# K, V and the first two Q blocks of a decoder trunk advance together over k

**Trace summary.** One profiled execution on the slowest core, in us unless ns is written; L12 is line 12 of the kernel. 1 busy time (PEld: TensorE's weight loads), 2 busy tenths in 40 slices (PEclk: granted clock), 3 DMA queues, 4 the chain that ended last, 5 costly groups with the idle time before them and its releaser, 6 DMA issues.

```text
span 334.9 us, 5929 instructions; the slowest of 8 cores (331.7 to 334.9 us)
## 1 busy us (share of the span) xinstructions
PE 326.9 (98%) x2643; PEld 318.4 (95%) x2643; DVE 68.7 (21%) x197; ACT 54.3 (16%) x158; POOL 6.6 (2%) x17
## 2 busy tenths in 40 slices
PE   6899999999999999999999999999999999999995
PEld 5689897999999999999999999999999999999995
DVE  0611591401011211100111111662112110000100
ACT  1324343002011111111111111612111110000000
POOL 0000300010000000000000000000000000000000
PEclk9799999999999999999999999999999999999999
DMA  6999999999999999997777787669998988900000
GB/s 146 370 313 333 331 278 338 340 156 120 325 345 349 338 347 345 335 312 254 261 266 265 269 262 270 230 230 300 290 273 303 286 273 327 295 15 16 2 16 18
DMA packets 14633, 84.94 MB, mean 254 GB/s; under 512 B 2208, under 2 KB 3632, under 8 KB 4752
## 3 DMA queue, kind: packets, MB, share of 16 engines
q1 hardware_dynamic: 14192, 84.14, 78.6%
q0 software_dynamic: 272, 0.39, 0.4%
q10 hardware_dynamic: 144, 0.03, 0.1%
HBM read 83.79 MB, written 0.93 MB: 253 GB/s over the span
## 4 chain that ended last, share of the span: by engine, by line
PE 96%; DMA 2%; SPq 0%; DVE 0%; ACT 0%; issue 0%; DVEq 0%
PE acc L367 92%; DMA residual<-in_x_cols 2%; PE acc L457 1%; PE acc L496 1%; PE acc L482 1%; PE acc L581 0%; PE acc L385 0%; PE acc L509 0%; PE acc L429 0%; PE acc L442 0%; PE acc L474 0%; SPq L306 0%; PE acc L413 0%; ACT acts L658 0%; PE acc L489 0%; PE acc L420 0%
## 5 line engine op out<-in xcount | busy, mean ns | idle before, releaser
L367 PE MATMUL acc<-acts,w_raw 128*128 128x148 f32 (+3 forms) x1312 | 166.9, 289 | 3.0 <-ACT acts L658 3.0
L367 PEld LDWEIGHTS acc<-acts,w_raw 128*128 128x128 f32 x1312 | 162.6, 191 | 7.5 <-issue 4.1
L367 PE MATMUL acc<-hidden,w_raw 128*128 128x148 f32 (+1 forms) x1024 | 122.4, 282 | 0.0
L367 PEld LDWEIGHTS acc<-hidden,w_raw 128*128 128x128 f32 x1024 | 122.2, 190 | 0.0
L1016 DVE TENSOR_SCALAR s_sb<-acc 128x296 f32<-128x296 f32 (+1 forms) x32 | 14.1, 449 | 89.6 <-PE acc L367 85.1
L827 ACT ACTIVATE hidden<-s_sb 128x296 f32<-128x296 f32 (+1 forms) x32 | 13.7, 437 | 97.9 <-DVE s_sb L1016 97.9
L1023 DVE TENSOR_TENSOR t_sb<-acc,rs 128x148 f32<-128x148 f32 (+1 forms) x16 | 4.9, 304 | 104.4 <-PE acc L367 104.4
L367 PE MATMUL acc<-mix,w_raw 128*128 128x148 f32 x128 | 16.3, 289 | 0.0
L367 PEld LDWEIGHTS acc<-mix,w_raw 128*128 128x128 f32 x128 | 16.2, 190 | 0.0
L658 ACT ACTIVATE acts<-residual,params 128x148 f32<-128x148 f32 (+2 forms) x20 | 7.8, 428 | 35.1 <-DVE residual L989 20.4
L768 ACT ACTIVATE pool_h<-residual,params 128x4 f32<-128x4 f32 x8 | 2.4, 298 | 56.4 <-DVE residual L1025 56.4
(11 more groups left out here) (125 smaller groups left out, 104.7 us busy)
## 6 DMA issues: line engine op xcount, KB each, us to landing
w_raw<-in_stream SPq DMA_DIRECT2D x77, 1024.0 KB, 8.8
residual<-in_x_cols SPq DMA_DIRECT2D x4, 276.0 KB, 8.4
out_y_cols<-residual SPq DMA_DIRECT2D x4, 132.0 KB, 2.4
w_raw<-in_stream SPq DMA_DIRECT2D x2, 256.0 KB, 7.2
w_raw<-in_stream SPq DMA_DIRECT2D x1, 512.0 KB, 8.9
masks<-in_masks SPq DMA_DIRECT2D x1, 266.0 KB, 15.6
const<-in_const SPq DMA_DIRECT2D x1, 192.0 KB, 10.5
out_pool_new<-tail POOLq DMA_DIRECT2D x1, 76.0 KB, 5.0
```

The costliest lines, as they stand in the source:

```text
L367: ins_ = nc.tensor.matmul(acc[:, bank, c0:c0 + n], w, x, start=first, stop=last)
```

**Starting point.**

- Median of 3 runs: 336.12 us (335.48 to 361.53)
- Profiled execution, its own time: 336.8 us
- Its span, slowest core: 334.9 us (cores: 331.7 to 334.9)
- TensorE matmul busy: 326.9 us (98%)
- VectorE, ScalarE, GpSimd busy: 68.7, 54.3, 6.6 us
- Share of the ending chain on TensorE: 96%
- HBM read: 83.79 MB

**Reference program.**

```python
def rmsnorm(x, g):
    xf = x.astype(jnp.float32)
    y = xf * lax.rsqrt(jnp.mean(xf * xf, axis=-1, keepdims=True) + EPS)
    return (y * g.astype(jnp.float32)).astype(x.dtype)

# layer 0 (even)
h = rmsnorm(x, norm_mix[0])                      # 1024 channels
z = h @ w_in_even[0]                             # 1024 x 2304
xa, gc, gb, q, k, v = jnp.split(z, SPLITS, -1)   # 512, 512, 512, 512, 128, 128
ya = short_conv(xa, gc, gb, ...)                 # gated, causal, width 3
q, k = rmsnorm(q per head), rmsnorm(k per head)
yb = attention(q, k, v)                          # 8 heads of 64, 2 kv heads, window 128, sinks
x = x + concat([ya, yb]) @ w_out_even[0]
x = x + square(relu(rmsnorm(x) @ w_up[0])) @ w_down[0]
# layer 1 (odd): pooling mixer, then the same kind of MLP
```

**Modification.** The stream's first four blocks are regrouped. Block p (p = 0 to 3) now holds the tiles of k = 2p and 2p + 1 for the four outputs K, V, Q0 and Q1, so four PSUM banks accumulate side by side and each block needs only one pair of x. Q0 and Q1 go to banks of their own, as do all Q outputs, and the transposed V moves to bank 7. The queue now issues half of block 0, the params (before in ScalarE's queue), x pair 0, the other half, x pair 1, block 1, x pair 2, block 2, x pair 3, block 3. The mean matrix (1/1024 everywhere) is written by GpSimd and is no longer part of the constants. K is read after block 3 instead of block 0, and its statistics move behind block 4. There are 40 warm-up matmuls instead of 36.

```diff
-WARM_UPS = 36
+WARM_UPS = 40
...
+B_FIRST = 4
...
 def stream_tiles():
...
-    in_cols = [16, 17] + [12 + t for t in range(4)]
+    for p in range(B_FIRST):
+        tiles += [("in", 2 * p + i, n) for n in (16, 17, 12, 13) for i in range(2)]
+    in_cols = [14, 15]
...
         def q_out(i):
-            return acc[:, 2 + i, 0:2 * N0].rearrange("p (a n) -> p a n", a=2)
+            return acc[:, 2 + 2 * i:4 + 2 * i, 0:N0]
...
             def first_block(b):
-                sp.dma_start(raw_block(b), stream[0, :, b * BW:(b + 1) * BW]).then_inc(first_in[b], 16)
+                sp.dma_start(raw_block(b), stream[b // CB, :, b % CB * BW:(b % CB + 1) * BW]).then_inc(first_in[b], 16)
 
             for i in range(4):
                 if i < 2:
                     cols = slice(BW // 2 * i, BW // 2 * (i + 1))
                     sp.dma_start(raw_block(0)[:, cols], stream[0, :, cols]).then_inc(half_in[i], 16)
+                if i == 0:
+                    sp.dma_start(prm[:, 0:G_ALL], ins["params"]).then_inc(params_in, 16)
                 sp.dma_start(xT[:, 2 * i:2 * i + 2, :], ins["x_cols"][:, 2 * i:2 * i + 2, :]).then_inc(x_in[i], 16)
-            for b in range(1, CB):
-                first_block(b)
-            for c in range(1, CHUNKS):
-                if c == 2:
+                if i:
+                    first_block(i)
+            for c in range(B_FIRST // CB, CHUNKS):
+                if c == B_FIRST // CB:
                     sp.dma_start(const[:, :], ins["const"]).then_inc(const_in, 16)
...
             nc.gpsimd.memset(zeros[:, :], 0.0).then_inc(zeros_ready, 1)
+            nc.gpsimd.memset(mean_w[:, :], 1.0 / D).then_inc(mean_w_ready, 1)
...
-                nc.tensor.matmul(acc[:, bank, 0:width], const[:, C_MEAN:C_MEAN + P], sums[:, 0, 0:width],
+                nc.tensor.matmul(acc[:, bank, 0:width], mean_w[:, :], sums[:, 0, 0:width],
...
+            def first_products(b):
+                for i in range(BT):
+                    if b == 0 and i == BT // 2:
+                        pe.wait_ge(half_in[1], 16)
+                    out, k = i // 2, 2 * b + i % 2
+                    if out == 0:
+                        pe.wait_ge((scaled_even, scaled_odd)[k % 2], b + 1)
+                    x = slice(0, NX) if out < 2 else slice(C_HALO, C_FAR)
+                    product(b, i, out, 0, acts[:, k, x], k == 0, k == KC - 1)
...
                 if b == 2:
+                    pe.wait_ge(mean_w_ready, 1)
+                    mean(0, 7, NX)
+                if b == 4:
                     pe.wait_ge(const_in, 16)
-                    mean(0, 7, NX)
-                if b == 3:
                     k_stats()
-                if b == 4:
                     turn_v()
+                if b == 5:
                     q_stats(0)
...
-            act.dma_start(prm[:, 0:G_ALL], ins["params"]).then_inc(params_in, 16)
...
             def scale_k():
                 dve.wait_ge(rs_ready[0], 1)
-                dve.wait_ge(block_done, 2)
+                dve.wait_ge(block_done, B_FIRST)
```

More of the change, by code:

```diff
@@ L57 @@
 CB = 2
-B_K, B_V, B_Q, B_CONV, B_OUT = 0, 1, 2, 6, 18
+B_Q, B_CONV, B_OUT = 2, 6, 18
 B_OUT2 = B_OUT + 4
@@ L81 @@
 G_ALL = 54
-C_ID, C_MEAN, C_HEAD, C_COLS = 0, P, 2 * P, 3 * P
+C_ID, C_HEAD, C_COLS = 0, P, 2 * P
 def up_tile(b, first):
@@ L170, in trunk_program @@
         pool_old = place("pool_old", [P, KC, PM])
+        mean_w = place("mean_w", [P, P])
         zeros = place("zeros", [P, 2 * W], BF16)
@@ L219, in trunk_program @@
         half_in = [sem(f"half_in{i}") for i in range(2)]
-        first_in = [sem(f"first_in{i}") for i in range(CB)]
+        first_in = [sem(f"first_in{i}") for i in range(B_FIRST)]
         raw_in = [sem(f"raw_in{i}") for i in range(RAW_SLOTS)]
@@ L228, in trunk_program @@
         eps_ready, masks_ready = sem("eps_ready"), sem("masks_ready")
-        zeros_ready, conv_old_ready, pool_old_ready = sem("zeros_ready"), sem("conv_old_ready"), sem("pool_old_ready")
+        zeros_ready, mean_w_ready, conv_old_ready, pool_old_ready = sem("zeros_ready"), sem("mean_w_ready"), sem("conv_old_ready"), sem("pool_old_ready")
         squared = sem("squared")
@@ L376, in wait_raw @@
                     pe.wait_ge(half_in[0], 16)
-                elif b < CB:
+                elif b < B_FIRST:
                     pe.wait_ge(first_in[b], 16)
                 elif b % CB == 0:
-                    pe.wait_ge(raw_in[c % RAW_SLOTS], 16 * (c // RAW_SLOTS + (c % RAW_SLOTS > 0)))
+                    pe.wait_ge(raw_in[c % RAW_SLOTS], 16 * (c // RAW_SLOTS + (c % RAW_SLOTS >= B_FIRST // CB)))
             def mean(n, bank, width):
                 pe.wait_ge(sums_ready[n], 1)
-                nc.tensor.matmul(acc[:, bank, 0:width], const[:, C_MEAN:C_MEAN + P], sums[:, 0, 0:width],
+                nc.tensor.matmul(acc[:, bank, 0:width], mean_w[:, :], sums[:, 0, 0:width],
                                  start=True, stop=True).then_inc(mean_made[n], 1)
+            def first_products(b):
[7 more added lines that the diff above has]
+                    product(b, i, out, 0, acts[:, k, x], k == 0, k == KC - 1)
             def in_block(b):
[L389 to L392, removed]
+                if b < B_CONV:
+                    bank, c0, x = b, 0, slice(C_HALO, C_FAR)
                 else:
@@ L404, in in_block @@
                 for k in range(KC):
[L405 to L408, removed]
                     product(b, k, bank, c0, acts[:, k, x], k == 0, k == KC - 1)
@@ L418, in turn_v @@
                 pe.wait_ge(kv_scaled, 2)
+                pe.wait_ge(rs_ready[0], 2)
                 for j, (c, n) in enumerate(((0, W), (C_OWN, W), (C_SAMPLE, T_S), (C_FAR, HALO))):
-                    ins_ = nc.tensor.transpose(acc[0:n, 5, P * j:P * (j + 1)], vT[:, c:c + n], ident)
+                    ins_ = nc.tensor.transpose(acc[0:n, 7, P * j:P * (j + 1)], vT[:, c:c + n], ident)
                 ins_.then_inc(v_turned, 1)
@@ L427, in q_stats @@
                 else:
-                    pe.wait_ge(rs_ready[0], 2)
+                    pe.wait_ge(v_ready, 1)
                 nc.tensor.matmul(acc[:, 6 + i, 0:2 * N0], const[:, C_HEAD:C_HEAD + P],
@@ L436, in masks_first @@
                     pe.wait_ge(masks_ready, 1)
-                    pe.wait_ge(v_ready, 1)
+                    pe.wait_ge(q_scaled, 2)
                 else:
@@ L592, in _ @@
                 wait_raw(b)
-                if b < B_OUT:
+                if b < B_FIRST:
+                    first_products(b)
+                elif b < B_OUT:
                     in_block(b)
@@ L730, in copy_v @@
                 act.wait_ge(v_turned, 1)
-                nc.scalar.activation(v_rows[:, 0:2, :], acc[:, 5, 0:2 * P].rearrange("p (j n) -> p j n", j=2), ACT.Copy)
-                nc.scalar.activation(v_rows[0:T_S, 2, :], acc[0:T_S, 5, 2 * P:3 * P], ACT.Copy)
-                nc.scalar.activation(v_rows[0:HALO, 3, :], acc[0:HALO, 5, 3 * P:4 * P], ACT.Copy).then_inc(v_ready, 1)
+                nc.scalar.activation(v_rows[:, 0:2, :], acc[:, 7, 0:2 * P].rearrange("p (j n) -> p j n", j=2), ACT.Copy)
+                nc.scalar.activation(v_rows[0:T_S, 2, :], acc[0:T_S, 7, 2 * P:3 * P], ACT.Copy)
+                nc.scalar.activation(v_rows[0:HALO, 3, :], acc[0:HALO, 7, 3 * P:4 * P], ACT.Copy).then_inc(v_ready, 1)
             def square_q(i):
@@ L1146, in constants @@
     ident = np.eye(P)
-    mean_all = np.full((P, P), 1.0 / D)
     mean_head = np.kron(np.eye(2), np.full((DH, DH), 1.0 / DH))
@@ L1159, in constants @@
     masks = np.where(np.concatenate([own, small], 1), 0, NEG)
-    return np.concatenate([ident, mean_all, mean_head], 1).astype(np.float32), masks.astype(np.float32)
+    return np.concatenate([ident, mean_head], 1).astype(np.float32), masks.astype(np.float32)
 def columns(rows):
```

**Effect.** Change in run time: +0.54%.

The changed kernel is slower by half a per cent: the ratio to the kernel before is 1.0054, with a 95% interval of 1.0032 to 1.0076. With the 335.48 us that the kernel before took in the same series, that is some 337.3 us (335.48 x 1.0054), outside the range that was given. The ratio leaves out 10 of the 13 executions of the changed kernel and 2 of 13 of the kernel before, in which some cores had a mean granted TensorE clock near 0.915 and took about 358 us or more and which put the plain median of the changed kernel at 361.2 us. So the ratio rests on three executions of the changed kernel (336.90, 336.91 and 338.65 us) and eleven of the kernel before.

What follows compares the result with a forecast made beforehand. TensorE was taken to bound the kernel. From savings of 1.9 us at full clock or 1.0 us if the clock falls, it took 1.5 us off the median of 336.1: 334.6 us, range 333.0 to 336.2.

Steps and rivals of the forecast that it cites:

- TensorE is the bound, and only the first 24 us matter: Whole kernel: TensorE's chain has almost no gap once products start, so the gain must come from the slowest core's first 24 us.
- The last x pair lands near 14.4 us, the sums come near 18.7, and block 3 ends near 22.1: Start, full clock: x pair 3 lands at 14.4 us, not 11.8; block 3 ends where Q1 ended at 23.98, saving 1.9 us.
- The wait for K's second x pair goes: Core 0, 10.55 to 11.02 us: about 2.9 us of work per x pair removes TensorE's 0.47 us wait.
- If the clock still falls: First four blocks: the clock falls despite longer warm-ups; block 2 ends near 19.6 us, block 3 near 23.0, saving 1.0 us.
- the old gap: TensorE's standstill between the warm-ups and the first product, until 9.38 us on core 0; a gap of 2 us was to remain.
- Cores that start early gain nothing: Cores like core 6, never slowed, where 40 matmuls and the mean already ended at 19.38 us: no gain.
- The gain of 1.5 us off the median: Whole kernel: 1.5 us taken off the median of 336.1 us, after savings of 1.9 us at full clock or 1.0 us.
- The other side: Loads near 250 GB/s, pair 3 near 17 us, TensorE waits for sums, block 3 ends near 25: 337.1 us; no separate chance.
- The old fall: Core 0 before the change: TensorE's granted clock was 0.5 (1.2 GHz) at 12 to 14 us and 0.83 at 14 to 16.

**Why the prediction was wrong.**

The cause of the measured 0.54% is a new wait on TensorE in front of the mean matmul (the product that turns the sums of squares of x into its norm), and the half clock that follows it on some cores. The changed load order puts two more weight blocks ahead of the last pair of x, and the mean, which needs all of x, stayed behind the third block of products (block 2). TensorE is done with that block at 15.7 to 17.8 us and the sums are there at 18.4 to 18.9, so all eight cores of the profile stand still for 1.0 to 2.8 us. With only the mean moved one block later, the wait was gone, the median span of the undisturbed cores (those with a mean granted clock above 0.98) fell from 333.1 to 331.75 us, and none of 16 lost its clock, where 21 of 68 did without that edit. Up to the end of block 2 the two kernels are the same, so what they differ in comes behind it. Of the 21, only core 3 of the profile shows where the stretch at half clock lies; for the others it is inferred from their mean clock. No ratio of whole executions backs the cure, for in none of the 6 executions of that kernel were all cores undisturbed.

Point by point:

- **TensorE is the bound, and only the first 24 us matter.** Right. From the first scores matmul to the end of the span each core takes 299.0 to 299.9 us with and without the change.
- **The last x pair lands near 14.4 us, the sums come near 18.7, and block 3 ends near 22.1.** The times came out: the pair landed at 14.2 to 14.7 us, the sums were complete at 18.4 to 18.9, and block 3 ended at 22.2 to 22.7 us on the seven cores that kept their clock. The landing was in part luck. The loads were to run at 380 to 400 GB/s, which core 0 of the kernel before had at 8 to 12 us; in the changed kernel they ran at 274 to 298 GB/s from 5 to 14 us. What made up for it is that x came sooner: VectorE began on the first pair at 6.0 to 7.35 us, against 8.65 on that core 0.
- **The wait for K's second x pair goes.** Right: no core shows a wait for it any more, though four wait 0.15 to 0.70 us for a weight block. But in its place came a longer one. The forecast counted only when block 3 ends and took TensorE's arrival from the latest starters, at 9.4 us. In the changed kernel the first product started at 6.95 to 8.3 us, so TensorE reached the mean 1 to 2.8 us too early.
- **If the clock still falls, block 2 ends near 19.6 us and block 3 near 23.0.** This is the step that failed. It put the fall only at the old gap, behind the warm-ups, where by its own sum (block 2 done at 19.6 us, sums at 18.7) it would have been hidden in part, and it left a gain of 1.0 us. The fall came at the new gap, with nothing after it to wait for: core 3 stood still for 2.84 us, ran at 1.2 GHz until about 24.6 us, and ended block 3 near 25.2 us instead of 22.1.
- **Cores that start early gain nothing.** Right. Cores at full clock have a median span of 332.7 us against 332.8 before, and the earliest rather lost: core 6 took 331.7 us in the profile before and 333.1 after. So the change had only the slow cores' loss to give back, and it made more of those: 21 of 68 undisturbed cores had a low-clock stretch, against 14 of 100 with the kernel before. The time is that of the slowest of eight cores, and one such core, at a median of 334.5 us, is enough; in all three executions on which the ratio rests the slowest core is one of them.
- **The gain of 1.5 us off the median.** Too large even without a fall. It was read on core 0 of an execution of 336.8 us, a core whose clock had fallen, and taken off the median. In the changed kernel the slowest of the seven cores at full clock took 333.2 us; with the 1.9 us between the slowest span and the time (335.0 and 336.91) that makes some 335.1 us (an estimate), 0.4 below the 335.48 us of the kernel before.
- **The other side: pair 3 lands near 17 us because the loads run near 250 GB/s, and the time is 337.1 us.** The time came out so, and TensorE did wait for the sums, but not for that reason: pair 3 landed at 14.2 to 14.7 us, and TensorE was there too early. Block 3 ended near 25 us only on the core whose clock fell.

The old fall, which the prediction knew, is this row of the kernel before (core 0, 12 to 14 us; the granted clock is 0.50):

```profile
12.00:14.00 2.00, 2.00 (x6) 1.51 (x5) 1.93 (x3) 1.36 (x2) 0.00 (x0) 0.50 1.01 379
```

The small parts (params in the sync queue, 40 warm-ups, mean matrix on chip) were measured alone at a ratio of 1.0005, interval 0.9976 to 1.0034. They are not the loss, and no gain on the slowest core is seen. With the four x pairs loaded first and the mean left in its place, the wait for the sums was gone and the full-clock cores took 331.4 us, but TensorE waited for the second weight block instead, and 14 of 34 undisturbed cores lost their clock. What one fall costs can be read in one execution of the changed kernel: the 32 matmuls behind the mean took 7.52 us on core 3 and 5.04 us on core 0.

What stays open is the time of the whole kernel with the mean moved. Its undisturbed cores suggest a gain over the kernel before of about a microsecond (331.75 against 332.9 us), but no undisturbed execution shows it. Open too is whether filling the wait keeps the clock up: with 12 matmuls on zeros in it 1 of 12 cores lost it, too few to say.

**What to carry to other kernels.**

When loads are reordered so that products can start earlier, follow the other reader of the same data too. Here x feeds both the products and the norm, and the point at which TensorE needs the norm has to move back with it. Set the forecast against the earliest core at each wait as well as the latest. Here a wait that TensorE did not have before cost up to 2.84 us and, on some cores, a stretch at half clock behind it. The cores without such a stretch took as long as before, 332.7 against 332.8 us, so in this kernel, timed by the slowest of eight cores, the second part decides.

**What the runs showed of the hardware.**

TensorE's clock fell at some waits and not at others of nearly the same length. Core 3 of the changed kernel waited 2.84 us; its clock fell during the wait, near 17.8 us, and TensorE then worked at 0.50 (1.2 GHz) for some 6 us. Core 5 of the same execution waited 2.70 us and ran the 32 matmuls behind it in 5.04 us, at full clock:

```profile
19.08 0.70 PE L392 MATMUL acc<-sums,mean_w 128*128 128x276 f32 x2 [2.70 <-DVE sums L1087]
19.62 5.04 PE L374 MATMUL acc<-acts,w_raw 128*128 128x276 f32 x32
```

Elsewhere it fell behind a shorter wait: with the small parts alone (K, V and Q in turn), core 7 waited 2.23 us for the weights of V, took up work at 15.28 us at a clock of 1.00, and was at 0.51 from 16 to 17 us. What tells these cases apart the traces don't show.

The Trainium skill, in "TensorE: Matmul & The Clock Gate", section "HAM oscillation — how this bites in real kernels", describes matmuls that begin at half rate again after a wait for data. The stretch of core 3 at 0.50, from the mean at 18.56 us to about 24.6 us, agrees with it. Core 5 shows that a wait of nearly the same length need not bring it.

The arrival of x differed with the queue of the params. With them in ScalarE's queue (the kernel before) VectorE began to scale the first pair of x at 6.0 to 9.0 us across the eight cores; with the params in the sync queue and the x and weight loads in the old order it was 6.2 to 7.2 us, each in one execution. The first products then started at 7.5 to 8.4 us, against 7.0 to 9.7. That the earliest start is later may be due to the four more warm-ups, which no run separates.
